# Twelve expert places of 64 slots instead of 96, with the experts ordered on chip by their counts

## The chip, the cores and the metric

The kernel runs on one core of a Trainium2 chip. The metric is device time in microseconds of one execution, as the median of several runs. A profiled execution gives a trace. Its engines are PE (matrix products; PEld is its weight load), DVE, ACT and POOL (element-wise work; POOL also issues indirect transfers) and SP (issues the weight transfers). Transfers run on 16 DMA engines that all queues share.

## The reference, cut to what matters

One layer: a mixer (gated linear attention and dilated attention), then a mixture of experts over 512 tokens with 32 experts, 4 per token, then a norm. The mixer is not touched by the change. The experts compute:

```python
def moe(xn, router_w, router_b, w_gate_up, b_gate_up, w_down, b_down):
    logits = (xn @ router_w + router_b).astype(jnp.float32)
    top_v, top_e = lax.top_k(logits, TOP_K)
    gates = jax.nn.softmax(top_v, axis=-1)
    ...
    def expert_block(args):
        xb, e = args
        h = xb @ w_gate_up[e] + b_gate_up[e]
        gate = jnp.minimum(h[:, ::2], SWIGLU_LIMIT)
        up = jnp.clip(h[:, 1::2], -SWIGLU_LIMIT, SWIGLU_LIMIT)
        act = (up + 1.0) * (gate * jax.nn.sigmoid(SWIGLU_ALPHA * gate))
        return act @ w_down[e] + b_down[e]
    ...
    contrib = y_pad[dest] * g_s[:, None].astype(y_pad.dtype)
    return jax.ops.segment_sum(contrib, tok_s, num_segments=N)
```

All is float32. One expert has 8 MB of gate and up weights (1024 x 2048) and 4 MB of down weights (1024 x 1024). The 2048 choices are spread unevenly. Worked out from the reference's inputs, the counts of experts 0, 1 and 31 are 59, 76 and 58; those of the other 29, sorted, are 90, 79, 75, 75, 75, 75, 72, 71, 70, 67, 64, 64, 64, 64, 63, 63, 63 and then 62, 61, 61, 60, 56, 56, 55, 55, 51, 50, 49, 45.

## The kernel before, in words

After the mixer and the router comes the stage `experts` (L1820). Each expert has 96 slots in a first block; choices beyond 96 would go to further blocks of 128 (`further_blocks`), which run after all experts and only if there are any.

**The weights** of an expert come as 12 transfers ("chunks") of 1 MB: eight of gate and up rows, four of down rows, issued by SP into a ring of 16 buffers (`expert_chunk` and `expert_chunk_late`). Chunk `body_chunk(e, q)` belongs to body e: q = 0 to 7 are the gate and up weights of expert e + 1, q = 8 to 11 the down weights of expert e. SP waits until PE has used the chunk that stood 16 earlier (`S["used"]`), then issues (L1742). The bias rows of gate and up (three small transfers for each expert, L1736) go over the same queue.

**PE** (`body_pe`) holds the slots as the stationary side, 32 slots by 128 rows at a time, and streams the weights past them. For a gate and up chunk it does 3 groups of 32 slots x 4 column parts = 12 products (`gate_up_chunk`, L1914); for a down chunk 24 of half the width (`down_chunk`, L1923). A trace shows two MATMUL records for each product. After chunk q = 9 of body e it turns the gathered rows of expert e + 2 (`turn_rows`, L1877), then starts the banks of expert e + 2 with the bias (`gate_up_bias`, L1907), for which it waits until those bias rows have landed. After q = 2 and 3 it turns the activations of expert e (`turn_act`, L1887). The last expert's down weights meet a whole 96-slot side (`last_down_chunk`, L1931).

**Around it**: DVE and ACT do the gated activation of 96 slots (L1998 to L2008, L1971). POOL gathers the token rows of expert e + 2 (`gather`, L1795: an indirect transfer of 128 rows of 4 KB; empty slots move nothing) and scatters the results of expert e with an accumulating indirect transfer for each 32-slot group (`scatter`, L1869). DVE writes the gather's index (`list_take`, L1781) at the start of body e.

**Ahead of it**: at the end of the routing stage, before a barrier of all engines, DVE computes where choices beyond 96 would go (`further_places`, L1804 to L1818). In `experts` DVE then does `further_experts` (L2026 to L2029) while PE works on expert 0.

The loop over the bodies is written out; the expert number is a constant in every instruction.

## Time and profile before

| | |
|---|---|
| median of 3 runs | 1790.75 us (1786.92 to 1792.79) |
| the profiled execution's own time | 1779.3 us |
| its span, first to last instruction | 1777.5 us |
| share of the span that PE is busy | 98% |
| share that DVE, ACT, POOL are busy | 25%, 21%, 12% |
| moved over the DMA engines | 500.28 MB |

The page gives busy time by engine and the span in 40 slices; the expert stage is the right part, from about slice 16 on. PE being busy in every slice is a mean over records whose ends are modelled, so the stage has to be read from the order of the matmuls, from what the transfers do in the same stretch, and from who waits for whom.

### The profile page before, as it was taken

The numbers are of one execution on the slowest core, as the hardware profiler recorded it, in microseconds if no ns is written. First come the engines' busy times: TensorE is split into PE (matmuls) and PEld (weight loads), VectorE is DVE, ScalarE is ACT, GpSimd is POOL, SyncE is SP. The second block draws the span as 40 slices with busy tenths as digits, with TensorE's granted clock in tenths as the row PEclk, the third lists the DMA queues.
The fourth block names the chain that finished last, engine by engine and source line by source line (L and its number), as shares of the span: only waits on it lengthen the run. The fifth ranks groups of instructions, "written<-read, shape, count | busy, mean of one in ns | idle before, by whom it ended". The sixth has DMA issues, their size and how long they took to land.

```text
span 1777.5 us, 36227 instructions
## 1 busy us (share of the span) xinstructions
PE 1747.7 (98%) x16447; PEld 991.4 (56%) x16448; DVE 449.8 (25%) x692; ACT 379.0 (21%) x673; POOL 218.8 (12%) x182
## 2 busy tenths in 40 slices
PE   9999999999999999999999999999999999999997
PEld 7877778898888883344344344344344334334333
DVE  4147255527323562110010010010011011011003
ACT  4254222238421241111111111111111111101102
POOL 1000000000000014112111211211211211211211
PEclk9999999999999999999999999999999999999998
DMA  5321254411334398999999999999999999999963
GB/s 191 128 85 58 77 162 121 117 68 40 117 114 145 123 395 317 373 400 396 387 397 394 384 399 393 386 401 393 390 391 401 386 401 394 388 399 399 390 255 103
DMA packets 112150, 500.28 MB, mean 281 GB/s; under 512 B 19512, under 2 KB 29712, under 8 KB 62400
## 3 DMA queue, kind: packets, MB, share of 16 engines
q1 hardware_dynamic: 92272, 479.12, 69.7%
q0 software_dynamic: 18672, 16.74, 4.4%
q10 hardware_dynamic: 1056, 2.16, 0.6%
q8 instruction: 125, 2.05, 0.5%
q14 instruction: 25, 0.20, 0.0%
HBM read 486.07 MB, written 21.15 MB: 285 GB/s over the span
## 4 chain that ended last, share of the span: by engine, by line
PE 61%; DMA 1%; DVE 0%; POOL 0%; issue 0%; ACT 0%; DVEq 0%; POOLq 0%
PE psum L1914 37%; PE psum L1923 18%; PE psum L1887 2%; PE psum L1877 1%; PE psum L1907 1%; PE psum L1931 1%; DMA h_sb<-normed_rows,row_index 1%; PE psum L244 0%; DVE expert_chunk L2053 0%; DVE h_sb L2201 0%; POOL total_rstd L2136 0%; PE psum L2042 0%; PE psum L2036 0%; ACT up_values L2157 0%; DVE gate_values L2201 0%
## 5 line engine op out<-in xcount | busy, mean ns | idle before, releaser
L1914 PE MATMUL psum<-expert_chunk,rowsT 128*32 128x512 f32 x2976 | 328.6, 593 | 0.0
L1914 PE MATMUL psum<-expert_chunk_late,rowsT 128*32 128x512 f32 x2976 | 328.5, 593 | 0.0
L1998 DVE TENSOR_SCALAR gate_values<-psum 128x768 f32<-128x768 f32 x32 | 30.6, 957 | 913.0 <-PE psum L1914 913.0
L1869 POOL DMA_INDIRECT residual_rows<-h_sb,piece_row x93 | 145.5, 1565 | 850.1 <-ACT h_sb L1979 803.1
L1914 PEld LDWEIGHTS psum<-expert_chunk_late,rowsT 128*32 128x32 f32 x2976 | 93.4, 110 | 202.9 <-issue 200.5
L1914 PEld LDWEIGHTS psum<-expert_chunk,rowsT 128*32 128x32 f32 x2976 | 93.5, 110 | 202.4 <-issue 199.7
L290 DVE TENSOR_TENSOR chunk_lo<-chunk,chunk_hi 128x2048 fp32r<-128x2048 f32 x48 | 110.0, 2291 | 257.8 <-ACT chunk_hi L286 239.3
L1923 PE MATMUL psum<-expert_chunk_late,activationsT 128*32 128x256 f32 x3072 | 172.2, 380 | 0.0
L1923 PE MATMUL psum<-expert_chunk,activationsT 128*32 128x256 f32 x2880 | 161.3, 380 | 0.0
L321 PE MATMUL psum<-xT_hi,chunk_hi 128*128 128x512 f32 x384 | 150.3, 391 | 4.3 <-DVE chunk_lo L290 1.7
L321 PE MATMUL psum<-xT_lo,chunk_hi 128*128 128x512 f32 x384 | 149.5, 389 | 0.0
L321 PE MATMUL psum<-xT_hi,chunk_lo 128*128 128x512 f32 x384 | 149.5, 389 | 0.0
L1923 PEld LDWEIGHTS psum<-expert_chunk_late,activationsT 128*32 128x32 f32 x3072 | 98.1, 110 | 73.8 <-issue 13.5
L286 ACT CAST chunk_hi<-chunk 128x2048 fp32r<-128x2048 f32 x48 | 91.8, 1912 | 189.7 <-PE psum L321 158.1
L1923 PEld LDWEIGHTS psum<-expert_chunk,activationsT 128*32 128x32 f32 x2880 | 92.1, 110 | 69.2 <-issue 12.6
L321 PE MATMUL psum<-chunk_hi,xT_hi 128*128 128x512 f32 x288 | 113.6, 394 | 3.0 <-ACT gla_v L723 1.5
L321 PE MATMUL psum<-chunk_hi,xT_lo 128*128 128x512 f32 x288 | 112.7, 391 | 0.0
L321 PE MATMUL psum<-chunk_lo,xT_hi 128*128 128x512 f32 x288 | 112.6, 391 | 0.0
L1971 ACT ACTIVATE gate_sigmoid<-gate_values 128x768 f32<-128x768 f32 x32 | 27.0, 845 | 348.3 <-DVE gate_values L1998 348.3
L1899 ACT COPY activationsT<-psum 128x256 f32<-128x256 f32 x93 | 31.6, 374 | 296.9 <-PE psum L1887 296.9
L321 PEld LDWEIGHTS psum<-xT_hi,chunk_hi 128*128 128x128 f32 x384 | 72.1, 188 | 20.9 <-DVE chunk_lo L290 2.2
L321 PEld LDWEIGHTS psum<-xT_hi,chunk_lo 128*128 128x128 f32 x384 | 72.1, 188 | 15.2
(281 smaller groups left out, 1527.7 us busy)
## 6 DMA issues: line engine op xcount, KB each, us to landing
expert_chunk<-in_expert_w_gate_up SPq DMA_DIRECT2D x132, 1024.0 KB, 8.6
expert_chunk_late<-in_expert_w_gate_up SPq DMA_DIRECT2D x124, 1024.0 KB, 8.8
expert_chunk_late<-in_expert_w_down SPq DMA_DIRECT2D x68, 1024.0 KB, 9.0
expert_chunk<-in_expert_w_down SPq DMA_DIRECT2D x60, 1024.0 KB, 9.3
chunk<-in_w_in SPq DMA_DIRECT2D x38, 1024.0 KB, 5.1
chunk<-in_w_branch_gla SPq DMA_DIRECT2D x4, 1024.0 KB, 5.0
chunk<-in_w_mix_out SPq DMA_DIRECT2D x4, 1024.0 KB, 5.0
gla_v<-in_x SPq DMA_DIRECT2D x4, 512.0 KB, 9.7
```

Of the source, the lines that this page charges most:

```text
L286: act.copy(self.whi[c][:], self.raw[c][:]).then_inc(self.hi_done[c], 1)
L290: dve.tensor_tensor(self.wlo[c][:], self.raw[c][:], self.whi[c][:].bitcast(F32), ALU.subtract).then_inc(self.lo_done[c], 1)
L321: last = pe.matmul(bank, stationary, moving, start=(k == 0 and n == 0), stop=(k == KT - 1 and n == 2))
L1869: pool.indirect_dma_start(pieces, bass.IndirectOffsetOnAxis(ap=self.piece_row[u][:, j:j + 1], axis=0), y[:, j * PIECE:(j + 1) * PIECE], No ...
L1877: last = pe.transpose(turned(f)[:, k, :], rows[taken, (HALF_KT * f + k) * P:(HALF_KT * f + k + 1) * P], self.ident[taken, taken])
L1887: last = pe.transpose(turned_act(j)[:, k * P:(k + 1) * P], a[:, (2 * j + k) * P:(2 * j + k + 1) * P], self.ident[:])
L1899: act.copy(dst[:, :, :, part_rows(j)].rearrange("p q k r -> p k q r"), turned_act(j).rearrange("p (k q r) -> p k q r", k=2, q=PARTS)).then ...
L1907: pe.matmul(bank, self.bias_place[part_rows(j), :], self.bias_rows[e % 2][part_rows(j), :].bitcast(F32R), start=True, stop=False)
L1914: last = pe.matmul(bank[part_rows(p), :], x[:, k, part_rows(j)], w[:, p // 2, p % 2 * COLS:(p % 2 + 1) * COLS], start=False, stop=(k == KT ...
L1923: last = pe.matmul(y_of(j)[part_rows(p), :], aT[:, q, kk, part_rows(j)], w[:, kk, p * PIECE:(p + 1) * PIECE], start=(q == 0 and kk == 0), ...
L1971: act.activation(sg[:, 0:HELD], gv[:, 0:HELD], ACT.Sigmoid, scale=SWIGLU_ALPHA).then_inc(S["sig"], 1)
L1998: dve.tensor_scalar(by_row(gv), gates_ups[:, :, :, :, 0], SWIGLU_LIMIT, None, ALU.min).then_inc(S["gu"], 1)
```

## The change

29 of the 32 experts (all but 0, 1 and 31) get their places in the loop at run time. Place 2 to 30 repeats a pattern of five: 64, 96, 64, 96, 96 slots; twelve places hold 64. DVE sorts the 29 counts by comparing all pairs (`order_experts`), and gives the 17 largest to the 96-slot places, the 12 smallest to the 64-slot places. SP and DVE load the expert's number into a register at each place, and the addresses of weights, bias rows and lists are made from it. Every per-expert loop over 32-slot groups runs `GROUPS_AT[e]` times (2 or 3) in place of 3. The gather moves 64 or 96 rows in place of 128. `further_places` knows the room of each expert (64 or 96), and has moved, with `further_experts`, from the routing stage to behind the first experts' lists. The bias rows of place e + 1 are issued behind the first chunk of body e, where before those of expert e + 2 were issued behind the ninth chunk of body e.

```diff
+FEW_SLOTS = 64
+ORDERED = slice(2, N_EXPERTS - 1)
+N_ORDERED = ORDERED.stop - ORDERED.start
+GROUPS_AT = tuple((FEW_SLOTS if p in range(ORDERED.start, ORDERED.stop) and (p - ORDERED.start) % 5 in (0, 2) else FIRST_SLOTS) // 32
+                  for p in range(N_EXPERTS))
...
-                self.further_places(dve)
...
+        at = slice(0, GROUPS_AT[e] * QUARTER)
         pool.sem_inc(self.moe["passed"], 1)
-        pool.indirect_dma_start(self.h[:, 0, :], None, self.normed, bass.IndirectOffsetOnAxis(ap=self.index[u][:, 0:1], axis=0),
+        pool.indirect_dma_start(self.h[at, 0, :], None, self.normed, bass.IndirectOffsetOnAxis(ap=self.index[u][at, 0:1], axis=0),
...
+    def order_experts(self, dve):
+        M, counts = N_ORDERED, self.counts[:, ORDERED]
+        rank_at, number = self.order[:, 0, :], self.order[:, 1, :]
+        key, by_count, pick, place = self.key, self.by_count, self.pick, self.place_expert
+        link = self.link("dve", dve)
+        link(dve.scalar_tensor_tensor(out=key[:], in0=counts, scalar=float(N_EXPERTS), in1=number, op0=ALU.mult, op1=ALU.add))
+        link(dve.tensor_tensor(pick[:], key[:].unsqueeze(1).to_broadcast([P, M, M]), key[:].unsqueeze(2).to_broadcast([P, M, M]),
+                               ALU.is_gt))
+        link(dve.tensor_reduce(by_count[:], pick[:], AX.X, ALU.add))
+        link(dve.tensor_tensor(pick[:], by_count[:].unsqueeze(1).to_broadcast([P, M, M]),
+                               rank_at.unsqueeze(2).to_broadcast([P, M, M]), ALU.is_equal))
+        link(dve.tensor_tensor(pick[:], pick[:], number.unsqueeze(1).to_broadcast([P, M, M]), ALU.mult))
+        link(dve.tensor_reduce(place[:], pick[:], AX.X, ALU.add))
+        dve.tensor_copy(self.expert_at[:, ORDERED], place[:]).then_inc(self.moe["ordered"], 1)
+        link(dve.memset(self.room[:], float(FIRST_SLOTS)))
+        link(dve.tensor_scalar(by_count[:], by_count[:], float(N_MANY), -float(FIRST_SLOTS - FEW_SLOTS), ALU.is_ge, ALU.mult))
+        link(dve.tensor_tensor(self.room[:, ORDERED], self.room[:, ORDERED], by_count[:], ALU.add))
+
+    def expert_in(self, engine, place):
+        if place not in range(ORDERED.start, ORDERED.stop):
+            return place
+        return engine.value_load(self.expert_at[0:1, place:place + 1], min_val=ORDERED.start, max_val=ORDERED.stop - 1)
...
-            for j, bank in enumerate(h_banks):
+            for j, bank in enumerate(h_banks[0:GROUPS[e]]):
...
-                for j in range(G):
+                for j in range(GROUPS[e]):
...
+                at_place = [0, 1]
+
                 def body(sp, e):
+                    if e == 1:
+                        sp.wait_ge(S["ordered"], 1)
+                    if e:
+                        at_place.append(self.expert_in(sp, e + 1))
...
-                            self.load_gate_up(sp, c, e + 1, q)
+                            self.load_gate_up(sp, c, at_place[e + 1], q)
                         else:
-                            self.load_down(sp, c, e, q - GU)
-                        if q == GU and e < E - 2:
-                            self.load_bias_rows(sp, e + 2, e)
+                            self.load_down(sp, c, at_place[e], q - GU)
+                        if q == 0 and e:
+                            self.load_bias_rows(sp, at_place[e + 1], e + 1)
...
                 list_index(dve, 1)
+                self.order_experts(dve)
                 dve.wait_ge(S["tables_in"], 48)
-                further_experts(dve)
...
+                for e in range(2):
+                    pieces_take(dve, bass.ds(e, 1), e)
+                self.further_places(dve)
+                further_experts(dve)
                 over_bodies(dve, body_dve)
```

PE in bodies 0 and 1, from the down weights of expert 0 to those of expert 1, before. A row counts products; x48 of L1923 is two down chunks, L1877 the turned rows, L1907 the bias, L1914 gate and up, L1887 the turned activations:

```order
L1923 MATMUL psum<-expert_chunk,activationsT 32x256 x48
L1877 MATMUL psum<-identity_sb,h_sb 128x96 x8
L1907 MATMUL psum<-bias_rows,bias_place_r 128x512 x3
L1923 MATMUL psum<-expert_chunk,activationsT 32x256 x48
L1914 MATMUL psum<-expert_chunk,rowsT 32x512 x36
L1887 MATMUL psum<-identity_sb,h_sb 128x128 x4
L1914 MATMUL psum<-expert_chunk,rowsT 32x512 x12
L1887 MATMUL psum<-identity_sb,h_sb 128x128 x2
L1914 MATMUL psum<-expert_chunk_late,rowsT 32x512 x48
L1923 MATMUL psum<-expert_chunk_late,activationsT 32x256 x48
```

The same place with the change (L1986, L1939, L1970, L1977 and L1950 are the same functions at their new lines):

```order
L1986 MATMUL psum<-expert_chunk,activationsT 32x256 x48
L1939 MATMUL psum<-identity_sb,h_sb 128x64 x8
L1970 MATMUL psum<-bias_rows,bias_place_r 128x512 x2
L1986 MATMUL psum<-expert_chunk,activationsT 32x256 x48
L1977 MATMUL psum<-expert_chunk,rowsT 32x512 x24
L1950 MATMUL psum<-identity_sb,h_sb 128x128 x4
L1977 MATMUL psum<-expert_chunk,rowsT 32x512 x8
L1950 MATMUL psum<-identity_sb,h_sb 128x128 x2
L1977 MATMUL psum<-expert_chunk_late,rowsT 32x512 x32
L1986 MATMUL psum<-expert_chunk_late,activationsT 32x256 x48
```

Nothing changes places; the gate and up products of place 2 are 64 where they were 96, its bias 2 where it was 3.

SP from the last chunks of body 1 into body 2, before; L1742 is a chunk, L1736 the bias rows:

```order
L1742 DMA expert_chunk_late<-in_expert_w_down 128x2048
L1736 DMA bias_rows<-biases_hi_lo 8x512 x3
L1742 DMA expert_chunk_late<-in_expert_w_down 128x2048 x3
L1742 DMA expert_chunk<-in_expert_w_gate_up 128x2048 x8
```

And with the change; L1852 loads the expert's number, the ISA rows make addresses of it:

```order
L1775 DMA expert_chunk_late<-in_expert_w_down 128x2048 x4
L1852 TENSOR_LOAD expert_at_place
L1852 ISA x2
L1775 ISA
L1775 DMA expert_chunk<-in_expert_w_gate_up 128x2048
L1769 ISA
L1769 DMA bias_rows<-biases_hi_lo 8x512 x3
L1775 ISA
L1775 DMA expert_chunk<-in_expert_w_gate_up 128x2048
```

The bias rows of one expert stand four chunks later in the queue, three of them past the point of PE's order at which they are read, and a register load stands ahead of each body's first chunk.

## Rows read from the trace of the kernel before

**Rows 1.** The page: PE's busy share, and the DMA engines by slice in tenths
```profile
PE 1747.7 (98%) x16447; PEld 991.4 (56%) x16448; DVE 449.8 (25%) x692; ACT 379.0 (21%) x673; POOL 218.8 (12%) x182
DMA  5321254411334398999999999999999999999963
```

**Rows 2.** Timeline of PE, one expert: start us, us, work, count
```profile
765.42 0.50 PE L1907 MATMUL psum<-bias_rows,bias_place_r 32*128 32x512 f32 x3
765.84 5.39 PE L1923 MATMUL psum<-expert_chunk_late,activationsT 128*32 128x256 f32 x96
771.05 7.91 PE L1914 MATMUL psum<-expert_chunk,rowsT 128*32 128x512 f32 x72
...
782.56 10.51 PE L1914 MATMUL psum<-expert_chunk,rowsT 128*32 128x512 f32 x96
792.88 5.36 PE L1923 MATMUL psum<-expert_chunk_late,activationsT 128*32 128x256 f32 x96
...
798.98 0.50 PE L1907 MATMUL psum<-bias_rows,bias_place_r 32*128 32x512 f32 x3
```

**Rows 3.** Stretches: length, busy PE, PEld, DVE, ACT, POOL, granted clock, DMA share, GB/s
```profile
1000.00:1033.57 33.57, 33.57 (x404) 13.68 (x403) 3.95 (x7) 3.93 (x9) 5.76 (x4) 1.00 1.02 389
1700.00:1710.00 10.00, 10.00 (x177) 5.98 (x171) 3.77 (x5) 1.70 (x3) 0.00 (x0) 1.00 0.99 404
1710.00:1720.00 10.00, 10.00 (x107) 3.44 (x100) 0.00 (x0) 1.85 (x5) 4.69 (x3) 1.00 0.75 256
```

**Rows 4.** What SP's queue waited for, 800 to 1700: us, times, longest
```profile
SPq L1742 <- PE psum L1914: 485.8, 216, 3.0
SPq L1742 <- PE psum L1923: 275.1, 106, 3.6
```

**Rows 5.** Transfers: loads 735 to 900, then 1500 to 1700 (landing last); queues 800 to 1700
```profile
expert_chunk<-in_expert_w_gate_up SPq DMA_DIRECT2D x22, 1024.0 KB, 8.3
...
expert_chunk<-in_expert_w_gate_up SPq DMA_DIRECT2D x28, 1024.0 KB, 10.7
...
DMA packets 63223, 354.32 MB, mean 394 GB/s; under 512 B 12670, under 2 KB 19594, under 8 KB 21950
...
q1 hardware_dynamic: 47578, 338.65, 93.6%
...
L1742 SPq DMA_DIRECT2D expert_chunk_late<-in_expert_w_down x68: 327/328/360, 718.3 to 1711.2; - x68
...
DMA to landing us min/median/max: 5.3/8.8/13.7
```

**Rows 6.** Timeline of PE at the end: last bias, last down chunks, what follows
```profile
1705.28 0.50 PE L1907 MATMUL psum<-bias_rows,bias_place_r 32*128 32x512 f32 x3
...
1744.45 13.97 PE L1931 MATMUL psum<-expert_chunk_late,rowsT 128*96 128x512 f32 x32
```

**Rows 7.** Timeline of DVE and POOL around the first experts
```profile
665.58 0.17 DVE L1804 TENSOR_SCALAR extra_blocks<-tokens_of_expert 128x32 f32<-128x32 f32 x1
...
669.28 0.23 DVE L1818 TENSOR_SCALAR place_in_further<-place_in_further 128x128 f32<-128x128 f32 x1
...
684.09 0.86 DVE L2026 TENSOR_TENSOR blocks_before<-past,block_starts_sb 128x672 f32<-128x672 f32 x1 [0.59 <-DMA h_sb<-in_norm_final_g]
...
714.37 0.15 DVE L1781 CAST row_index<-lists_of_experts 128x1 int32<-128x1 f32 x1
...
715.37 1.12 POOL L1795 DMA_INDIRECT h_sb<-normed_rows,row_index  x1 [5.92 <-DVE row_index L1781]
```

**Rows 8.** Gathers by line: us to landing
```profile
DMA to landing us min/median/max: 6.0/12.5/14.0
```

**Rows 9.** The register load at the end of SP's program: ns min/median/max
```profile
L2301 SPq TENSOR_LOAD <-further_blocks x1: 837/837/837, 1773.2 to 1773.2; - x1
```

**Rows 10.** PE after the barrier, and the granted clock there (columns of rows 3)
```profile
673.50 0.57 PE L1907 MATMUL psum<-bias_rows,bias_place_r 32*128 32x512 f32 x3 [3.05 <-PEq L145]
...
670.00:680.00 10.00, 6.95 (x45) 3.56 (x48) 0.69 (x1) 0.96 (x2) 4.10 (x5) 0.83 0.64 233
```

More of the change, by code:

```diff
@@ L48, with most_further @@
 FIRST_SLOTS = 96
-MOST_FURTHER = SEQ * TOP_K // (FIRST_SLOTS + 1)
+FEW_SLOTS = 64
[3 more added lines that the diff above has]
+                  for p in range(N_EXPERTS))
+GROUPS_BEFORE = tuple(sum(GROUPS_AT[:p]) for p in range(N_EXPERTS + 1))
+N_FEW = sum(n * 32 == FEW_SLOTS for n in GROUPS_AT)
+N_MANY = N_ORDERED - N_FEW
+def most_further():
+    choices, most = SEQ * TOP_K, SEQ * TOP_K // (FIRST_SLOTS + 1)
+    for few in range(1, N_FEW + 1):
+        for many in range(N_MANY + 1):
+            if few * (FEW_SLOTS + 1) + N_MANY * (FEW_SLOTS + 1) + many * (FIRST_SLOTS - FEW_SLOTS) <= choices:
+                left = choices - few * (FEW_SLOTS + 1) - N_MANY * (FEW_SLOTS + 1) - many * (FIRST_SLOTS - FEW_SLOTS)
+                most = max(most, few + many + left // (FIRST_SLOTS + 1))
+    return most
+MOST_FURTHER = most_further()
 SWIGLU_LIMIT, SWIGLU_ALPHA = 7.0, 1.702
@@ L93, in shape_constants @@
     c["bias_row"] = e
+    order, many, few = [], 0, 0
+    for p in range(ORDERED.start, ORDERED.stop):
+        if GROUPS_AT[p] * QUARTER == FEW_SLOTS:
+            order.append(N_MANY + few)
+            few += 1
+        else:
+            order.append(many)
+            many += 1
+    numbers = np.stack([np.array(order), np.arange(ORDERED.start, ORDERED.stop)]).astype(np.float32)
+    c["order"] = np.broadcast_to(numbers[None], (P, 2, N_ORDERED)).copy()
     c["quadrant"] = (np.arange(P) // QUARTER).astype(np.float32)[:, None].copy()
@@ L1802, in further_places @@
         link = self.link("dve", dve)
-        counts = self.counts[:]
-        link(dve.tensor_scalar(extra[:], counts, float(FIRST_SLOTS), None, ALU.is_gt))
+        room, over = self.room, self.over
+        link(dve.tensor_tensor(over[:], self.counts[:], room[:], ALU.subtract))
+        link(dve.tensor_scalar(extra[:], over[:], 0.0, None, ALU.is_gt))
         for n in range(1, NB):
-            link(dve.tensor_scalar(past[:], counts, float(FIRST_SLOTS + n * P), None, ALU.is_gt))
+            link(dve.tensor_scalar(past[:], over[:], float(n * P), None, ALU.is_gt))
             link(dve.tensor_tensor(extra[:], extra[:], past[:], ALU.add))
@@ L1833, in experts @@
         quadrant = self.sb(stack, "quadrant_sb", [P, 1])
+        self.key, self.by_count, self.place_expert = (self.sb(stack, n, [P, N_ORDERED]) for n in (
+            "count_and_expert", "rank_by_count", "expert_at_place_f"))
+        self.pick = self.sb(stack, "ordered_pick", [P, N_ORDERED, N_ORDERED])
+        self.over = self.sb(stack, "counts_over_room", [P, E])
         last_weight = self.sb(stack, "last_weight", [P, 1])
@@ L1876, in turn_rows @@
                 for k in range(HALF_KT):
-                    last = pe.transpose(turned(f)[:, k, :], rows[taken, (HALF_KT * f + k) * P:(HALF_KT * f + k + 1) * P],
-                                        self.ident[taken, taken])
+                    last = pe.transpose(turned(f, e)[:, k, :],
+                                        rows[slots_of(e), (HALF_KT * f + k) * P:(HALF_KT * f + k + 1) * P],
+                                        self.ident[slots_of(e), slots_of(e)])
                 last.then_inc(S["x_turned"], 1)
@@ L1916, in gate_up_chunk, with down_chunk @@
             last.then_inc(S["used"], 1)
-        def down_chunk(pe, c, q):
+        def down_chunk(pe, c, e, q):
             w = chunk_here(pe, c)
             for kk in range(2):
-                for j in range(G):
+                for j in range(GROUPS[e]):
                     for p in range(PARTS):
@@ L1958, in body_pe @@
                 if q == 3:
-                    turn_act(pe, e, range(2, G))
+                    turn_act(pe, e, range(2, GROUPS[e]))
                 if q == 9 and more:
@@ L1976, in rows_out @@
             if e:
-                act.wait_ge(S["scattered"], 16 * G * e)
-            for j in range(G):
+                act.wait_ge(S["scattered"], 16 * BEFORE[e])
+            for j in range(GROUPS[e]):
                 act.activation(y[:, j * PIECE:(j + 1) * PIECE], y_of(j), ACT.Copy,
```

86 lines of the change are left out of this document (45 added, 41 removed).

## The prediction, made before the change was run

> **What bounds the kernel now.** I read the page first: PE is busy for 98% of the span, and the DMA engines are at nine tenths or more in every slice of the expert stage [rows 1]. Two resources look full at once, so the page can't say which sets the pace. PE's timeline can: one expert takes 798.98 - 765.42 = 33.56 us, with no gap between rows [rows 2]. In such a stretch PE is busy for all 33.57 us, and the DMA share is 1.02 at 389 GB/s [rows 3]. Then the waits: between 800 and 1700 SP waits 761 us, in 322 waits, always for PE to free a buffer [rows 4]. So PE sets the pace today and the loads follow it. But they follow with nothing to spare: the engines' share is already 1, and the time from issue to landing grows from 8.3 us early in the stage to 10.7 us late, where the quickest load took 5.3 [rows 5]. Over some 800 us the loads fall 2.4 us behind, about 0.3%. That is the row on which this prediction turns: taking work from PE uncovers a second bound that lies almost at the same place.
>
> What PE's pace costs at the end is larger. The last load is issued at 1711.2 [rows 5] and landed by about 1719.5 (DMA share 0.75 between 1710 and 1720) [rows 3], while PE goes through its last down chunks until 1744.45 + 13.97 = 1758.4 [rows 6]. A full ring lies between the two: 39 us in which nothing is loaded. From 1758.4 to the end at 1777.5 there are 19.1 us that the change leaves alone.
>
> **PE's part.** Eight gate and up chunks cost 2 x 10.51 = 21.0 us, four down chunks 5.39 + 5.36 = 10.75 us [rows 2]. A 64-slot place does two groups of three: 7.0 + 3.6 us less, with some 0.4 us of bias and turned rows and activations, so 11 us; its body's work is 22.6 us instead of 33.6. Twelve of them take 132 us from PE, and over 31 bodies PE needs 29.3 us a body. If PE were the bound, the time would fall by 132 us. DVE and ACT do a third less there, off the path.
>
> **The loads' part.** All 384 MB still come. The landing times say that the loads need about 33.6 us a body at the traffic of today. PE's 22.6 us bodies drain the ring within a few places, and from then on PE waits for weights. What the change takes from the DMA engines is in the gather: 128 rows over 16 engines are 8 rows each, and the filled rows are the first 64 or so, so half of the engines carry all of them. The weight queue moves 338.65 MB in 93.6% of 16 x 900 us [rows 5], 25.1 GB/s an engine, so a 4 KB row is about 0.163 us and the busy engines carry 1.31 us a body. With 96 rows it is 6 each (0.33 us less), with 64 rows 4 each (0.65 us less): 17 x 0.33 + 12 x 0.65 = 13 us, if the most loaded engines set the pace. If the sum of the traffic sets it, it is 0, since the same filled rows move. A gather takes 12.5 us to land [rows 8], longer than a 1 MB load, which speaks for loaded engines; I take 10 of 0 to 13.
>
> **At the start.** `further_places` leaves the stretch ahead of the barrier: 665.58 to 669.5 [rows 7]. PE itself ends only at 673.50 - 3.05 = 670.45 there [rows 10], so I take no gain; the bounds are 0 and 3.9 us. It lands behind the first lists, with `further_experts`: 21 operations at the old pace of 0.21 us are 4.3 us, three wider ones 2.2 us (by the 0.86 us of one [rows 7]), and a register load of up to 0.9 us and its two followers: about 7.7 us ahead of the index of place 2. Its gather moves from 715.4 [rows 7] to 723.1 and lands 6.0 to 12.5 us later [rows 8], at 729.1 to 735.6; PE turns those rows near 731. The delay is 0 to 4.6 us; I take 1. `order_experts` is five operations on 841 columns (about 1.07 us each by the same row) and some small ones up to the flag that SP waits for, some 6 us from 683.5. SP issues its next chunk at 691.8, so it is hidden with 2 us of cover; queued behind that wait are only loads, with two or three still under way. The register load for each body is 0.84 us on SP [rows 9], and an address operation for each chunk a small part of that, on a queue that waits 761 of 900 us [rows 4]: hidden, and once the loads are late SP is later than needed by less than the ring holds.
>
> **The bias rows** are the one new wait. They go over the weights' queue and now stand behind the first chunk of the next body, while PE wants them after the tenth chunk of this one. Before, some 12 of the 16 buffers were landed and waiting, and it would not have mattered. With the loads late, PE must stop after each tenth chunk until three more chunks have landed. Behind it on PE stand two down chunks and the next body. It costs the loads nothing (some 12 buffers are still on order), but at the end PE starts its last stretch that much later.
>
> **The sum.** Last landing: 1719.5 - 10 + 1 = 1710.5. The chunk behind which the last bias rows stand is 15 loads earlier: 15.7 MB at 394 to 404 GB/s [rows 3, 5] are 39.5 us, so 1671.0. From that bias product to the end of the last down chunks took 1758.4 - 1705.3 = 53.1 us [rows 6]; two of the down chunks in it are now of a 64-slot place (5.39 / 3 less [rows 2]), so 51.3. PE comes to that point after a 96-slot body with little time in hand, so I add 1 us. 1671 + 51.3 + 1 + 19.1 = 1742 us of span. The profiled execution ran 1.8 us longer than its span, and the median of the runs lay 11.45 us above the profiled one; with both, 1755 us, 2.0% below 1790.75.
>
> **The rivals.**
> *The bias rows don't hold PE* (they may overtake on engines that are less loaded). Then the end follows the last landing: 1710.5 + 3.5 for one chunk (a quarter of 13.97) + 19.1 = 1733 of span, 1746 us.
> *Loads go faster once they are always queued.* 404 GB/s stands in one stretch with full share against a mean of 394 [rows 3, 5]. Held over the 1000 us it gives 25 us rather than the 10 taken: 1740 us. The Trainium skill (DMA: Bandwidth & Descriptors, section Measured) gives 341 GB/s for one 1 MB transfer and 425 for 16 MB. By an estimate from that page the 1000 us would be 927 and the time 1692; the trace has no stretch of an expert at that rate, and its full share at 389 speaks against it.
> *Loads go slower with a deep queue.* This is the case on the other side. Up to 15 loads will be outstanding where 10.7 / 2.8 are about four now, and the gathers and scatters go through the same engines. It decides at 4% (378 GB/s over the stage): that eats the 41 us that I forecast and 5 more. At 5% the time is 1755 + 50 = 1805. Against it: the share is 1 already, and the landing times crept by 2.4 us, they did not jump.
> *A cold PE.* PE idled 3.05 us at the barrier and then got 0.83 of its clock over 10 us [rows 10], a third of them at 1.2 rather than 2.4 GHz: 1.7 us lost. Each 64-slot place will hold a wait of several us. At 1.7 to 3.4 us a place PE needs 30 to 30.6 us a body, still under the loads' 33; only the last stretch may feel it, 1759. It would turn the sign only if a place lost 11.5 us, that is, ran wholly at the low clock; then PE paces again and the time is about 1930. The Trainium skill (TensorE: Matmul & The Clock Gate, section HAM oscillation) tells of a kernel in which every tile after a wait for DMA started cold; the row at the barrier agrees for one wait.
> *An extra block.* If a 64-slot place got 65 choices, a whole expert would be loaded again at the end, 12 x 2.8 us and its work, near 1800. The counts give 62 as the most.
>
> **How the numbers follow.** Forecast 0.62, its own range 1742 (all 13 us of the gather, a prompt start) to 1770 (none of them, a start 4.6 us late, a cold last stretch). Bias rows no hindrance 0.11; faster loads 0.11; a cold last stretch only 0.04; slower loads 0.10, half of it within 0.3% of the time before; cold throughout or an extra block 0.02. About 0.3% is what a measurement of this kernel can tell from no change. So faster 0.88, same 0.05, slower 0.07. The range that leaves out 2 in 10 is 1735 to 1776.
>
> **What would show it.** Right: PE waits for `expert_chunk` in the 64-slot bodies and for the bias rows; PE busy falls near 1747.7 - 132; landing medians of loads rise from 9 to 30 us or more; DMA share stays near 1 until about 1710 and PE's last down chunks end near 1722. Wrong: a DMA share under 0.95 in the middle of the stage (then something else holds the loads), a granted clock under 0.9 through whole bodies, gathers that land after 20 us or more, or a last landing past 1725.

## The result, and the profile after

| | median of the runs, us | range, us | profiled execution, us | its span, us |
|---|---|---|---|---|
| before | 1790.16 | 1786.92 to 1792.79 | 1779.3 | 1777.5 |
| after | 1774.03 | 1772.09 to 1775.91 | 1772.09 | 1770.1 |

The change makes the kernel faster by 0.9%: the ratio is 0.9912, with a 95% interval from 0.990 to 0.9925. Forecast were 1755 us, 2.0%. The sign is right and the time lies inside the forecast range, but 16 us came of the 36 forecast. The question of this study is where the other 19 us (1774 - 1755) are.

The page of the changed kernel, the two rows that answer to [rows 1]:

```profile
PE 1655.0 (93%) x14875; PEld 947.5 (54%) x14876; DVE 446.5 (25%) x704; ACT 364.9 (21%) x649; POOL 197.5 (11%) x170
DMA  5321254421334397999999999999999999999993
```

PE lost 92.7 us of its 1747.7, and the span only 7.4. The DMA engines are at nine tenths to the end, as they were. Next, what PE and SP's queue wait for between 735 and 1740 us (columns: engine, its work and whom it waits for; us, times, longest). The first row is PE's longest wait, the other two answer to [rows 4]:

```profile
PE psum L1970 <- DMA bias_rows<-biases_hi_lo: 54.0, 20, 5.6
...
SPq L1775 <- PE psum L1977: 66.5, 40, 2.8
SPq L1775 <- PE psum L1986: 26.2, 14, 5.8
```

Before, SP waited 761 us for PE, in 322 waits; now 92.7 us, in 54. The roles are exchanged: the loads set the pace and PE waits, at the bias product after the tenth chunk of a body, as forecast. Yet the loads themselves are no faster for being free. Stretches of the kernel after, as in [rows 3] (length, busy time of PE, PEld, DVE, ACT and POOL, granted clock, DMA share, GB/s):

```profile
900.00:1100.00 200.00, 178.63 (x2050) 72.65 (x2046) 21.19 (x42) 20.18 (x48) 27.24 (x20) 0.94 1.03 392
1300.00:1500.00 200.00, 174.73 (x1992) 69.72 (x1988) 21.28 (x42) 19.81 (x47) 27.77 (x21) 0.95 1.02 392
1710.00:1720.00 10.00, 10.00 (x94) 3.12 (x90) 0.00 (x0) 1.02 (x3) 0.00 (x0) 1.00 0.98 379
```

392 GB/s with PE waiting, where 389 and a mean of 394 stood with PE in the lead [rows 3, 5]. By the landing events of the trace the last load lands at 1736.7 us; in the kernel before it was 1719.5, and 1710.5 were forecast. The end of PE's timeline (answers to [rows 6]):

```profile
1698.87 0.51 PE L1970 MATMUL psum<-bias_rows,bias_place_r 32*128 32x512 f32 x3
...
1736.32 13.97 PE L1994 MATMUL psum<-expert_chunk_late,rowsT 128*96 128x512 f32 x32
```

The last bias product starts at 1698.87, just after chunk 368 has landed at 1698.2, and the last down chunks end at 1736.32 + 13.97 = 1750.3: 51.4 us for a forecast 51.3, and 19.8 us to the end for 19.1. So the tail went as the prediction drew it, only 27 us later. What it got wrong lies in the 1000 us of loads ahead of it. Two numbers from the trace's landing events stand for them below: when chunk 27 lands (the start; the chunks are numbered from 0 to 383 in the order of their issue), and the time from there to the last landing, 356 loads later.

| | chunk 27 lands | last load lands | between, us |
|---|---|---|---|
| before | 720.7 | 1719.5 | 998.8 |
| forecast | 721.7 | 1710.5 | 988.8 |
| after | 727.6 | 1736.7 | 1009.1 |

### The profile page after: what moved, and what is told of

Read it like the earlier page. It is cut to its first block, busy times and chain, and to the rows that moved or that the text cites. A ratio compares the mean times of both kernels' runs of the same rounds, so it can differ in the third digit from the quotient of the medians.

```text
span 1770.1 us, 34121 instructions
## 1 busy us (share of the span) xinstructions
PE 1655.0 (93%) x14875; PEld 947.5 (54%) x14876; DVE 446.5 (25%) x704; ACT 364.9 (21%) x649; POOL 197.5 (11%) x170
## 4 chain that ended last, share of the span: by engine, by line
SPq 26%; PE 20%; DMA 13%; issue 2%; DVE 0%; POOL 0%; ACT 0%; DVEq 0%; POOLq 0%
SPq L1775 22%; PE psum L1977 12%; DMA bias_rows<-biases_hi_lo 9%; PE psum L1986 5%; SPq L1769 4%; DMA expert_chunk_late<-in_expert_w_down 2%; DMA expert_chunk_late<-in_expert_w_gate_up 2%; DMA h_sb<-normed_rows,row_index 1%; PE psum L1994 1%; SPq L1852 1%; PE psum L1950 1%; PE psum L1970 0%; PE psum L1939 0%; PE psum L277 0%; DVE expert_chunk L2117 0%
## 5 line engine op out<-in xcount | busy, mean ns | idle before, releaser
L1977 PE MATMUL psum<-expert_chunk_late,rowsT 128*32 128x512 f32 x2592 | 288.0, 594 | 8.5 <-DMA expert_chunk_late<-in_expert_w_gate_up 8.5
L1977 PE MATMUL psum<-expert_chunk,rowsT 128*32 128x512 f32 x2592 | 288.9, 596 | 6.0 <-DMA expert_chunk<-in_expert_w_gate_up 6.0
L2061 DVE TENSOR_SCALAR gate_values<-psum 128x768 f32<-128x768 f32 (+1 forms) x32 | 27.5, 858 | 907.7 <-PE psum L1977 907.7
L1931 POOL DMA_INDIRECT residual_rows<-h_sb,piece_row x81 | 125.7, 1552 | 858.2 <-ACT h_sb L2042 780.5
L1977 PEld LDWEIGHTS psum<-expert_chunk_late,rowsT 128*32 128x32 f32 x2592 | 80.2, 110 | 187.7 <-issue 170.7
L1977 PEld LDWEIGHTS psum<-expert_chunk,rowsT 128*32 128x32 f32 x2592 | 80.5, 110 | 184.9 <-issue 172.4
L323 DVE TENSOR_TENSOR chunk_lo<-chunk,chunk_hi 128x2048 fp32r<-128x2048 f32 x48 | 110.0, 2291 | 257.7 <-ACT chunk_hi L319 239.3
L1986 PE MATMUL psum<-expert_chunk_late,activationsT 128*32 128x256 f32 x2688 | 165.5, 404 | 2.6 <-DMA expert_chunk_late<-in_expert_w_down 2.6
L1986 PE MATMUL psum<-expert_chunk,activationsT 128*32 128x256 f32 x2496 | 151.2, 399 | 7.7 <-DMA expert_chunk<-in_expert_w_down 7.7
L1986 PEld LDWEIGHTS psum<-expert_chunk_late,activationsT 128*32 128x32 f32 x2688 | 90.4, 117 | 79.3 <-issue 32.3
L1986 PEld LDWEIGHTS psum<-expert_chunk,activationsT 128*32 128x32 f32 x2496 | 83.3, 115 | 78.0 <-issue 30.4
L2034 ACT ACTIVATE gate_sigmoid<-gate_values 128x768 f32<-128x768 f32 (+1 forms) x32 | 24.5, 765 | 350.9 <-DVE gate_values L2061 350.9
L354 PEld LDWEIGHTS psum<-xT_lo,chunk_hi 128*128 128x128 f32 x384 | 72.1, 188 | 14.7
```

Source lines behind the costliest of these rows:

```text
L323: dve.tensor_tensor(self.wlo[c][:], self.raw[c][:], self.whi[c][:].bitcast(F32), ALU.subtract).then_inc(self.lo_done[c], 1)
L354: last = pe.matmul(bank, stationary, moving, start=(k == 0 and n == 0), stop=(k == KT - 1 and n == 2))
L1931: pool.indirect_dma_start(pieces, bass.IndirectOffsetOnAxis(ap=self.piece_row[u][:, j:j + 1], axis=0), y[:, j * PIECE:(j + 1) * PIECE], No ...
L1977: last = pe.matmul(bank[part_rows(p), :], x[:, k, part_rows(j)], w[:, p // 2, p % 2 * COLS:(p % 2 + 1) * COLS], start=False, stop=(k == KT ...
L1986: last = pe.matmul(y_of(j)[part_rows(p), :], aT[:, q, kk, part_rows(j)], w[:, kk, p * PIECE:(p + 1) * PIECE], start=(q == 0 and kk == 0), ...
L2034: act.activation(held(sg, e), held(gv, e), ACT.Sigmoid, scale=SWIGLU_ALPHA).then_inc(S["sig"], 1)
```

## The experiments

All are edits of the changed kernel unless they say otherwise. The kernel before took 1787.3 to 1788.2 us (medians of 13 or 14 runs) beside them.

### Bias rows back to where they were

```
-                    if e:
+                    if e == 1:
                         at_place.append(self.expert_in(sp, e + 1))
...
-                        if q == 0 and e:
+                        if q == 0 and e == 1:
                             self.load_bias_rows(sp, at_place[e + 1], e + 1)
+                        if q == GU and 0 < e < E - 2:
+                            at_place.append(self.expert_in(sp, e + 2))
+                            self.load_bias_rows(sp, at_place[e + 2], e + 2)
```

> The changed kernel with the bias rows of a place back where they were issued before, one chunk ahead of the chunk after which TensorE wants them. Theory (the bias rows stand behind the first chunk of the next body, so TensorE cannot start its last stretch before chunk 368 has landed): the last load still lands near 1736.7 us, the end follows it by one chunk (3.5) and the tail (19.8), span 1760, 10 us less than the changed kernel, about 1764 us. Rival (TensorE's last stretch is late for another reason, its clock or its own work): no change, 1774 us.

Measured: 1771.37 us (1770.56 to 1774.34), 2.7 us less than the changed kernel, and the ranges overlap. PE's wait for the bias rows is gone, but the waits moved to the chunks, and the end hardly follows. PE's timeline of this kernel at the end:

```profile
1701.98 7.93 PE L1977 MATMUL psum<-expert_chunk,rowsT 128*32 128x512 f32 x72 [0.64 <-DMA expert_chunk<-in_expert_w_gate_up]
...
1735.53 13.97 PE L1994 MATMUL psum<-expert_chunk_late,rowsT 128*96 128x512 f32 x32
```

After its wait for chunk 368 (0.64 us) PE works without a gap from 1701.98 to 1749.5: 47.5 us for the last sixteen chunks, which land within 37.7 us (1701.8 to 1739.5). So with or without the bias rows PE's own last stretch behind chunk 368 sets the end; the theory overlooked that, as did the rival of the prediction that gave 9 us for the same. The hold at the bias rows, 54 us in sum, costs about 3, hardly more than the runs scatter.

### Gathers of 128 rows again

```
-        at = slice(0, GROUPS_AT[e] * QUARTER)
+        at = slice(0, P)
```

> The changed kernel, but every gather asks for 128 rows as before. The prediction's term (rows of a gather are spread over the 16 engines, and an engine with more rows among the filled ones sets the pace): the loads take 10 us more in sum (0 to 13), 1784 us. Rival (only the filled rows move, and their sum counts): no change, 1774 us.

Measured: 1750.07 us (1747.98 to 1752.46), ratio to before 0.9795 (0.9772 to 0.9817). This one line is worth 24 us, in the direction that neither side expected: asking for *fewer* rows made the loads *slower*. The same stretches of this kernel:

```profile
900.00:1100.00 200.00, 181.52 (x2108) 73.94 (x2110) 21.19 (x42) 21.03 (x50) 32.35 (x23) 0.97 1.03 405
1300.00:1500.00 200.00, 177.73 (x2062) 72.47 (x2066) 21.28 (x42) 20.66 (x49) 31.44 (x22) 0.96 1.02 399
```

399 to 405 GB/s instead of 392, with a DMA share of 1.02 to 1.03 in both: a full share says nothing of how fast the packets are. From chunk 27 (728.1) to the last landing (1717.0) are 988.9 us, 20.2 less than in the changed kernel. Where they lie is seen around one gather. First the changed kernel, six us ahead of the first row of a gather of 96, the six us in which its rows move, and six behind; then the same for the same place with 128 asked for:

```profile
1003.60:1009.60 6.00, 6.00 (x60) 1.82 (x56) 0.00 (x0) 0.00 (x0) 0.00 (x0) 1.00 1.05 377
1009.60:1015.60 6.00, 6.00 (x68) 1.99 (x64) 0.43 (x1) 0.00 (x0) 0.00 (x0) 1.00 1.03 338
1015.60:1021.60 6.00, 4.63 (x75) 2.73 (x71) 3.52 (x7) 1.71 (x3) 0.00 (x0) 0.99 1.02 400
```
```profile
997.30:1003.30 6.00, 6.00 (x64) 1.81 (x59) 0.00 (x0) 0.00 (x0) 0.00 (x0) 1.00 1.06 378
1003.30:1009.30 6.00, 6.00 (x64) 1.81 (x60) 0.00 (x0) 0.00 (x0) 0.00 (x0) 1.00 1.02 420
1009.30:1015.30 6.00, 4.75 (x79) 2.77 (x71) 3.96 (x7) 1.70 (x3) 0.00 (x0) 1.00 1.02 410
```

75 filled rows move in either. With 96 asked for, the whole transfer falls to 338 GB/s while they do; with 128, it does not fall. The weights' queue in the middle stretch of each (packets, MB, share of 16 engines), changed kernel first:

```profile
q1 hardware_dynamic: 244, 1.72, 85.8%
```
```profile
q1 hardware_dynamic: 302, 2.20, 87.6%
```

The same share of the engines' time, a quarter more weights. Over all gathers between 760 and 1660 us, the trace's 8 KB packets (the weights') that start within 6 us of a gather's first row take 363 ns on average (62 rows or fewer filled) and 379 ns (more) in the changed kernel, 316 and 317 ns with 128 rows, and 311 in the kernel before. The excess over 316 ns, summed and divided by 16 engines, is 0.67 and 0.84 us a gather; 12 and 17 of them make 22 us, close to the 20.2 us of the landings.

### At most five loads under way

```
                         sp.wait_ge(S["used"], c - RING + 1)
+                        sp.wait_ge(self.chunk_loaded[(c - 5) % RING], 16 * ((c - 5) // RING + 1))
```

> The changed kernel, but SP issues a load only when the load five places before it has landed on all 16 engines, so at most five loads are under way instead of eleven. Theory A (a deep queue makes the loads slower): the pace of the loads falls from 33.94 us a body back to 33.7 or less, 27 bodies x 0.25 = 7 us less, 1767 us, and the 16 landings of one load lie within 6 us instead of 20. Theory B (the engine with the most work sets the pace, however deep the queue): the landings lie closer together and the time stays at 1774 us.

Measured: 1776.78 us (1773.40 to 1778.39): no gain. The 16 landings of one load lie within 7 to 11 us instead of 20, so the edit did what it was for; from chunk 27 to the last landing are 1011.0 us (1009.1 without it). The depth of the queue is not what slows the loads. Theory A falls, and with it the prediction's rival of a deep queue.

### The order alone, with TensorE's work as before

```
-GROUPS_AT = tuple(
+GROUPS_PLAN = tuple(
...
+GROUPS_AT = (FIRST_SLOTS // 32,) * N_EXPERTS
```

(`GROUPS_PLAN` takes the place of `GROUPS_AT` where the order and the number of small places are worked out.)

> The changed kernel with its order by counts, its registers and its place of the bias rows, but every place computes three groups of 32 as before, so TensorE's work is that of the kernel before. It isolates what the order and the registers cost. If the 6.9 us by which chunk 27 landed later in the profile of the changed kernel are real: 1790 + 6 = 1796 us. If they belong to that profile alone: 1791 us (the prediction's start term of 1 us).

Measured: 1787.55 us, ratio to before 1.0001 (0.9988 to 1.0014). Order and registers cost nothing that can be measured. In its profile chunk 27 lands at 732.0, later still, and yet the time is that of the kernel before; the last two runs take this up. But its gathers ask for 96 rows, and the landings show what that does even where PE leads: the time from issue to landing grows from 7.9 us (chunk 32) through 14.0 (chunk 104) and 21.8 (chunk 200) to 30.1 (chunk 356). The loads fall behind PE by 0.8 us a body on average, and the ring of 16 just covers it: the trace has no wait of PE between 735 and 1750 us. The same kernel with the gather's line of the section above, `at = slice(0, P)`, is the control:

> Order by counts, registers and the place of the bias rows of the changed kernel, every place with three groups and every gather of 128 rows as before: all that the change adds and nothing of what it takes away. With gathers of 96 rows this took 1787.6 us against 1788.1, and the loads fell behind TensorE by 22 us over the stage, hidden in the ring. Theory (the gathers alone did that): the time from issue to landing stays below 15 us to the end and the time is that of the kernel before, 1788 us.

Measured: 1784.39 us, ratio 0.9975 (0.9964 to 0.9986). The time to landing stays at 8 to 9 us to the end (7.7 at chunk 68, 8.7 at chunk 356), as the theory says; the time is even a quarter of a per cent below the kernel before, for which these runs give no cause.

### Why fewer rows disturb: all 128 filled, and 112

Two explanations fitted so far: with fewer rows an engine writes other partitions than those it writes with the weights (theory 1), or with fewer rows the filled ones lie on all sixteen engines instead of eight (theory 2). Two kernels tell them apart. The first gives the empty places of a list rows to fetch:

```
-        dve.tensor_copy(self.index[u][:], self.lists[:, at, 0]).then_inc(self.moe["index"], 1)
+        dve.scalar_tensor_tensor(out=self.none[:], in0=self.lists[:, at, 0], scalar=float(SEQ), in1=self.order[:, 2, 0:1],
+                                 op0=ALU.is_ge, op1=ALU.mult).then_inc(self.moe["filled"], 1)
+        dve.wait_ge(self.moe["filled"], self.n_filled)
+        dve.tensor_tensor(self.index[u][:], self.lists[:, at, 0], self.none[:], ALU.add).then_inc(self.moe["index"], 1)
```

> The kernel that gathers 128 rows, but the empty places of a list are given rows of their own to fetch (four times the partition's number), so all 128 rows of each gather move instead of some 62. It tells apart why a gather of 64 or 96 rows stretches the weights' packets, from some 317 to 400 ns over about 6 us, and one of 128 does not. Theory 1 (with 128 rows each engine writes the same partitions as with the weights, with fewer rows others): packets stay near 320 ns; the 66 more rows go to engines that carried none, the pace stays that of the fullest ones, 1750 to 1753 us. Theory 2 (with 128 rows the filled ones lie on eight engines, with fewer on all sixteen, and sixteen at once disturb the weights): packets stretch to 400 ns or more during the gather and the time is 1774 us or more.

Measured: 1752.86 us (1751.43 to 1753.25). Twice the rows move, and the weights' packets take 312 ns during it. Theory 2 falls. The second asks for 112 rows (`at = slice(0, 112)`):

> The changed kernel, but every gather asks for 112 rows, seven for each engine. Theory 1 (only eight rows to an engine fit the weights' own division): packets stretch as with 96 rows, 1770 to 1776 us. Theory 2 (number of engines that carry filled rows; here nine instead of eight): little stretch, 1750 to 1755 us.

Measured: 1781.60 us (1778.61 to 1786.94), and 364 and 370 ns a packet during a gather (62 filled rows or fewer, and more), as with 64 and 96. The time is above what either theory said, and 7.6 us above the changed kernel, for which these runs give no cause. 128 rows are quick and 112 are not, with the same rows filled: it isn't how many rows move, and not how many engines carry them.

### The loads in two halves

```
-        sp.dma_start(self.expert_ring[r][:], src).then_inc(self.chunk_loaded[r], 16)
+        for at in (slice(0, P // 2), slice(P // 2, P)):
+            sp.dma_start(self.expert_ring[r][at], src[at]).then_inc(self.chunk_loaded[r], 16)
```

(and the wait of `chunk_here` is for 32). First with gathers of 128 rows, then with those of the changed kernel:

> The kernel with gathers of 128 rows, but every 1 MB load is issued as two transfers, partitions 0 to 63 and 64 to 127, so that each engine writes four partitions of either half instead of eight in a row. Theory 1 (a gather disturbs the weights where its engines write other partitions than those of the weights' division): now the gather of 128 rows stretches the weights' packets, to 380 ns and more over its 6 us where 317 stood, and the time goes back from 1750 towards 1774 us. Theory 3 (any gather of less than eight rows an engine is slow, one of 128 is not, whatever the loads): packets stay near 320 ns and the time near 1750 us.

> The changed kernel with its gathers of 64 and 96 rows and loads issued in two halves of 64 partitions as in the run with 128 rows. Theory 1: the gathers of 64 rows, four to an engine, now fit the lower half of each load and stretch little (below 340 ns), those of 96 rows stretch as before (near 400 ns); about 1762 us if that is all. Theory 3: both kinds stretch as in the changed kernel, 1774 us.

Measured: 2481 us (2355 to 2506, its runs 6% apart) and 2320.5 us (2291 to 2380). Both theories had looked at the gathers alone, and all their times are far off: the loads disturb each other. The transfers of the second kernel between 900 and 1600 us (the row of all packets, the row of the weights' queue):

```profile
DMA packets 36460, 198.06 MB, mean 283 GB/s; under 512 B 8037, under 2 KB 12104, under 8 KB 13390
...
q1 hardware_dynamic: 29492, 189.31, 96.0%
```

283 GB/s from engines that are busy all the time (234 in the first kernel); in the same stretch the 8 KB packets take 561 ns in the first kernel and 462 in the second, on average. The direction is that of theory 1 (a transfer to fewer than all partitions puts several engines on the same partitions), and the size was foreseen by neither. The times can't decide between the two theories, since the halves slow the loads with or without a gather.

The packets around the gathers say more. Taken against those of the 20 us on either side (without the last us before a gather and four behind it), the packets in the six us from a gather's first row take 38 ns more in the first kernel (all 29 gathers of 128 rows). In the second they take 26 ns more at gathers of 96 rows (standard error 9), and no more at gathers of 64 (-5, standard error 11). With whole loads the same reckoning gives -2 ns at 128 rows, 59 at 96 and 40 at 64. So 128 rows, which disturbed nothing before, now disturb, and 64 rows no longer do, as theory 1 says and theory 3 does not. The differences are small beside the scatter of the disturbed loads: they speak for theory 1 and don't prove it.

The Trainium skill describes a division of transfers that would explain all of these runs. DMA: Bandwidth & Descriptors, section The descriptor swizzle: in a transfer to 128 partitions each of the sixteen engines writes the eight partitions of one SBUF port, engines 0 to 7 those of partitions 0 to 63 and engines 8 to 15 those of 64 to 127. SBUF — State Buffer, section Door 1: The DMA port swizzle: partitions 0 to 63 reach only eight of the sixteen ports. By the rule in the Trainium skill's page DMA: Bandwidth & Descriptors, section Why a DMA increments its semaphore by 16 and not by 1, a transfer to 64, 96 or 112 partitions is still divided over sixteen engines (it speaks of transfers in general and doesn't name indirect ones). So, as an inference from the three, a full transfer has an engine for each port, while in a smaller one some engines write partitions of other engines' ports, in the way of the weights. The runs fit in each case (128 rows 316 ns, fewer 363 to 379, the weights in halves 462 to 561). That it is the ports, no run here shows directly.

### What TensorE's saving is worth where the loads are no limit

```
+        half = slice(0, 2 if c < self.RING else 1)
-        sp.dma_start(self.expert_ring[r][:], src).then_inc(self.chunk_loaded[r], 16)
+        sp.dma_start(self.expert_ring[r][:, half, :], src[:, half, :]).then_inc(self.chunk_loaded[r], 16)
```

> The changed kernel, but after the first sixteen chunks only half of each chunk is loaded (the other half of the weights is left out); all of TensorE's work stays. It shows what TensorE's 132 us are worth where the loads are no limit. Theory (the loads alone hold the changed kernel): span 1777.5 - 132 + 6 = about 1650 us, no wait for chunks. Rival (the small places are held by something else: the chain of VectorE and ScalarE, the gathers, a low clock): above 1690 us.

Measured in one execution: 1655.97 us, span 1654.0, with PE busy all the time from 735 to 1600 us. A stretch of it:

```profile
1100.00:1300.00 200.00, 200.00 (x2403) 81.98 (x2399) 25.19 (x49) 23.57 (x55) 33.62 (x24) 1.00 0.78 239
```

The 132 us of PE are real (the span is 129 and 132 us below two later profiles of the kernel before, which stand at the end of this part), and the rest of the kernel could follow. Of the changed kernel's 1774 us the loads hold 118.

### The versions that follow from it

The first has gathers of 128 rows, the early bias rows, and the small places at 2, 3, 5, 8, 11, 14, 17, 20, 23, 26, 28 and 30:

```
+FEW_AT = (2, 3, 5, 8, 11, 14, 17, 20, 23, 26, 28, 30)
+GROUPS_AT = tuple((FEW_SLOTS if p in FEW_AT else FIRST_SLOTS) // 32 for p in range(N_EXPERTS))
```

> All that the runs so far point to: gathers of 128 rows, the bias rows issued a chunk ahead of where they are wanted, and the twelve 64-token places at 2, 3, 5, 8, 11, 14, 17, 20, 23, 26, 28 and 30, so that the last ordered place is a small one. From the 1750 us with 128 rows: 3.4 us less by the bias rows, 3.6 us less by the down chunks of place 30: 1743 us. Rival (the loads set the end there already, last landing near 1717 and then a chunk and the tail of 20 us): 1742 to 1745 too; a value above 1748 would say that the two edits bring nothing.

Measured: 1741.99 us (1740.18 to 1743.86), ratio 0.9745 (0.9729 to 0.9761).

In it the sixteen landings of a load fall in two groups: nine between 9.9 and 11.5 us after the issue, seven between 20 and 27.5 (chunk 383). The late ones should be the engines that carry the filled rows, those of the lower 64 partitions; the landings don't name their engines. The second version puts the small places' lists into the upper 64, where the gather and the turning then work:

```
+                pool.dma_start(self.lists_hi[FEW_SLOTS:P].rearrange("p e n -> p (e n)"),
+                               self.table[E:(FEW_SLOTS + 1) * E, :].rearrange("(p e) n -> p (e n)", e=E)).then_inc(S["lists_in"], 16)
...
+                    at = slice(FEW_SLOTS, P) if e in FEW_AT else slots_of(e)
```

> The 1742 us kernel, with the lists of the twelve small places in partitions 64 to 127, so that their filled rows are carried by the engines of the upper half, which land their part of a load 18 us ahead of the lower half. Theory (the engines that carry the filled rows set the pace, some 1.2 us a body, and the twelve small places now burden the others): last landing 10 to 14 us earlier, 1728 to 1733 us. Rival (the late engines are late for another reason): 1742 us.

Measured: 1730.79 us (1729.05 to 1732.91), ratio 0.968 (0.9663 to 0.9697), 43 us under the changed kernel. The last load lands at 1700.8 instead of 1714.6, 13.8 us earlier; the theory said 10 to 14. The two groups are gone, too: the landings of chunk 383 are now spread evenly from 8.3 to 27.3 us. The middle of the stage:

```profile
900.00:1100.00 200.00, 191.99 (x2280) 77.90 (x2276) 25.13 (x46) 22.11 (x51) 31.43 (x22) 1.00 1.03 409
1300.00:1500.00 200.00, 185.89 (x2208) 75.01 (x2200) 22.14 (x42) 21.25 (x50) 31.44 (x22) 1.00 1.02 407
```

That is what is expected if the fullest engines set the pace, once the gathers disturb nobody. The run with all 128 rows filled fits too: its 66 more rows, by that division on the other engines, cost 3 us.

### The kernel before, profiled twice more

> The kernel before, unchanged, profiled once more. Its first profiled execution took 1779.3 us, below all of its timed runs (1781.65 to 1793.56). If the 6.9 us by which chunk 27 lands later in the changed kernels belong to the change, it lands again near 721 us here. If the first profile of the kernel before was a quick one, it lands near 727 us here too, and the span is near 1788 us.

> The same once more, to see how much two profiled executions of one kernel differ at the start of the expert stage: chunk 27 near 721 us in both, or later in one of them.

Measured: 1784.75 and 1787.54 us, spans 1783.0 and 1785.7; chunk 27 lands at 728.2 and 728.6. PE at the start of the stage, in the changed kernel and then in the first of these two:

```profile
694.53 1.03 PE L1977 MATMUL psum<-expert_chunk,activationsT 128*32 128x512 f32 x2
695.96 1.02 PE L1977 MATMUL psum<-expert_chunk,activationsT 128*32 128x512 f32 x2 [0.40 <-issue]
697.37 1.02 PE L1977 MATMUL psum<-expert_chunk,activationsT 128*32 128x512 f32 x3 [0.39 <-issue]
```
```profile
696.70 1.07 PE L1914 MATMUL psum<-expert_chunk,activationsT 128*32 128x512 f32 x4 [0.47 <-issue]
698.13 1.06 PE L1914 MATMUL psum<-expert_chunk,activationsT 128*32 128x512 f32 x4 [0.37 <-issue]
699.54 1.77 PE L1914 MATMUL psum<-expert_chunk,activationsT 128*32 128x512 f32 x4 [0.35 <-issue]
```

For some 6 us PE's timeline has two to four matmul records (one or two products) every 1.4 us, where it has some twelve at full pace, and PE waits for nothing that the profile shows, in both kernels. The execution on which the prediction rests was the one without it. So the 6.9 us of the start aren't the change's: they are part of what the first profile lay under its own kernel's runs.

## Why the prediction was wrong

**What was right.** The loads were to become the bound, and did (half loads: 1656 us). PE waits where it was said, at the bias rows and the chunks; the tail of 51.3 us measured 51.4, the 19.1 behind it 19.8, chunk 368 landed 38.5 us ahead of the last one for a forecast 39.5. The order was there in time, 688.55 on DVE's timeline of the kernel after, and SP's next chunk was issued at 693.3; order and registers cost nothing (1.0001).

```profile
688.37 0.18 DVE L1844 CAST expert_at_place<-expert_at_place_f 128x29 int32<-128x29 f32 x1
```

The rivals of a deep queue and a cold PE didn't decide anything: the cap on the queue changed nothing, and with half loads the granted clock is 1.00.

A cold PE did come, though. PE's busy time was to fall by 132 us and fell by 92.7, and the clock accounts for the other 39.3. The stretch from 735 to 1740 us, in the kernel before and in the changed one (columns of [rows 3]):

```profile
735.00:1740.00 1005.00, 1005.00 (x12007) 409.00 (x12003) 118.53 (x205) 117.67 (x270) 171.78 (x119) 1.00 0.99 384
```
```profile
735.00:1740.00 1005.00, 921.63 (x10613) 371.34 (x10606) 109.72 (x209) 106.05 (x252) 151.91 (x108) 0.96 1.01 386
```

In the changed kernel 14 spells, 78.5 us in all, have a granted clock of 0.5 (1.2 of 2.4 GHz), which is 39.3 us of work at the full clock; before there is none. Each spell began in or just behind a wait of PE, twelve of them at the bias rows (waits of 1.4 to 5.6 us) and two at a chunk. The loss is 3.3 us for each small place, within the 1.7 to 3.4 of the rival, and it was hidden behind the loads, as the rival said: with the bias rows early the loss is 8.5 us, and that kernel is only 2.7 us quicker.

**The step that failed** is the gather's term, taken at -10 us from bounds of 0 and -13. The prediction counted how many filled rows an engine carries and found that fewer rows, spread wider, must be better. That the rows spread was right. But during each gather of 64 or 96 rows the weights' packets took 363 to 379 ns instead of the 316 beside 128 rows, by the likeliest explanation because only the 128 rows are divided as the weights are. Against gathers of 128 rows the term is +20.2 us in the landings and 24 us in the time. It was bounded at zero from above, by an argument that excluded a loss without a row that showed it: the trace of before holds no gather of fewer rows. The division that the Trainium skill's section The descriptor swizzle, named above, gives for 128 partitions could have raised the question; that fewer rows do harm, it doesn't say. One of the prediction's own signs of being wrong came with this step, a last landing past 1725 (1736.7); the others did not (DMA share 1.01 to 1.03, gathers landed within 14 us).

**Two more terms were off.** The loads had more in hand than was read from the landing times that crept by 2.4 us in [rows 5]: with gathers as before they need 988.9 us where PE's pace gave 998.8. That hid half of the gather's harm. It is also the forecast's own number, 988.8, reached by luck and not by its reason. And the base was a quick execution: 5.9 us of start that were not in it, against an offset of 13.25 us from span to median of which the changed kernel showed 3.9. The account from the forecast span to the measured one, in us: 5.9 (start) + 20.3 (loads) + 1.0 (chunk 368 closer to the last) - 0.3 (PE's wait there) + 0.1 + 0.7 (tail) = 27.7, from 1742.4 to 1770.1 us; less 9.3 for the offset, 18.4 of the 19 us between 1755 and 1774 (the rest is rounding).

**The rivals.** *Bias rows don't hold PE* was priced at 9 us and is worth 3, since PE has 47.5 us of its own work behind chunk 368. *Faster loads* was the case that had a mechanism in it: with the gathers in step and their rows shared between the engines, the loads run at 407 to 409 GB/s, above the 404 that it was built on. *Slower loads* was right that the gathers and the weights would meet in the engines, but looked for the cause in the queue's depth. None of them said that the row count itself could do harm. Two of their figures don't come out of the prediction's own rows: the gain that it forecast is 36 us (1790.75 - 1755), not 41, and a place wholly at the low clock would lose 22.6 us, as the 1930 assumes, not 11.5.

## What to carry to other kernels

Where weights stream through all engines in whole 128-partition loads, ask in a gather beside them for all 128 rows with the unused ones out of bounds, rather than for 64 or 96 (here 24 us of 1774). A DMA share of 1.0 doesn't tell that the transfers run at their best; look at GB/s, and at the packets' own times, in the few us in which another queue moves. And profile the kernel before more than once if a term of a few us is to be read from it: here one execution in three had chunk 27 landed some 7.5 us earlier than the other two.

## What the hardware showed that was not expected

Loads of 1 MB issued as two halves of 64 partitions run at 234 to 283 GB/s where whole ones reach 392 to 409, with the engines busy all the time. In the changed kernel eight to eleven 1 MB loads are under way between 850 and 1650 us; SP then stands in the issue itself. The issues of one kind of load by their duration (ns, shortest, median and longest), in the changed kernel:

```profile
L1775 SPq DMA_DIRECT2D expert_chunk<-in_expert_w_gate_up x132: 225/2090/6433, 617.9 to 1688.4; - x132
```

So the waits for PE vanish from SP's list without SP having become free: its time went into issues of 2.1 us, where [rows 5] shows 0.33. The sixteen engines then run apart until the first and the last part of one load land 20 us from each other, and stay so; holding them within 7 to 11 us with the cap made the kernel no quicker (1776.78 us). What the 1.4 us steps of PE at the start are, in both kernels, stays open.
